# Decode attention: pages of latents by one indirect gather per group, 19 slots filled ahead, keys turned in pairs

### What does this kernel compute?

```python
# DEC_BATCH = 8, DEC_SEQ = 8, PAST_LEN = 4096, PAGE_SIZE = 128, MLA_HEADS = 8
# KV_LORA = 256, ROPE_DIM = 32, all float32; page_table (8, 32) is a permutation of pool pages
def _latent_attention(q_lat, q_rope, ckv, kr, q_pos, k_pos):
    scores = (jnp.einsum("bqhc,btc->bhqt", q_lat, ckv)
              + jnp.einsum("bqhr,btr->bhqt", q_rope, kr)).astype(jnp.float32) * MLA_SCALE
    mask = k_pos[None, :] <= q_pos[:, None]
    scores = jnp.where(mask, scores, NEG_INF)
    p = jax.nn.softmax(scores, axis=-1).astype(ckv.dtype)
    return jnp.einsum("bhqt,btc->bqhc", p, ckv)

def one_seq(args):                       # of _mla_sample, mapped over the 8 sequences
    pt, ql, qr, cn, kn = args
    ckv = jnp.concatenate([cache_ckv[layer, pt].reshape(past, KV_LORA), cn], axis=0)
    kr = jnp.concatenate([cache_kr[layer, pt].reshape(past, ROPE_DIM), kn], axis=0)
    return _latent_attention(ql[None], qr[None], ckv[None], kr[None], q_pos, k_pos)[0]
```

### What does the change do?

The latents' groups are gathered by GpSimd, one indirect DMA of 128 rows of 4 KB, each waiting for the landing of the gather four before it; all slots, now 19, are filled during `cross_prompt`. SyncE loads the rotary keys of the odd groups by page, GpSimd gathers those of the even ones. Keys and rotary keys are turned in pairs of groups, after an iteration those of n + 6 to n + 9. The buffer of the queries' rows moves to make room, and the stores of `new_mem_k` and `new_mem_v` go behind SyncE's loads in `cross_prompt`.

```diff
--- before.py
+++ after.py
@@ -907,7 +907,7 @@
 
 G = NPAGES // 4
 NG = DECB * G
-S, LAG, NAT, NSC, RAWR, PRE = 4, G, G + 10, G + 4, 8, 16
+S, LAG, AHEAD, NAT, NSC, RAWR, IN_FLIGHT = 4, G, 6, G + 11, G + 4, 8, 4
 
 
 def decode_space(nc, k, at):
@@ -919,13 +919,13 @@
     e["pages"], e["rows"] = m("p5_pages", [P, DECB * NPAGES], I32), m("p5_rows", [P, NG], I32)
     e["row_in"] = m("p5_row_in", [P, 1])
     e["raw_r"] = m("p5_rawr", [P, RAWR, 4 * ROPE])
-    e["q_rows"] = m("p5_q_rows", [P, 2, KVL // 32, H * DECS])
     e["end"] = k["top"] + 4 * QT * H * QK - 16 * NAT * KVL
     assert m.at <= e["end"]
     m = Map(nc, e["end"])
     e["raw_c"] = m("p5_rawc", [P, NAT, 4, KVL])
     e["raw_in"] = [k["sem"](f"p5_raw_in{j}") for j in range(NAT)]
     e["raw_r_in"] = [k["sem"](f"p5_raw_r_in{j}") for j in range(RAWR)]
+    e["q_rows"] = Map(nc, k["q_rows_at"])("p5_q_rows", [P, 2, KVL // 32, H * DECS])
     e["q_in"] = [k["sem"](f"p5_q_in{j}") for j in range(2)]
     e["keys_done"] = k["sem"]("p5_keys_done")
     m = Map(nc, k["keys_at"])
@@ -941,18 +941,18 @@
 def turn_key_group(dve, e, n):
 
     s = n % NAT
-    dve.wait_ge(e["raw_in"][s], 64 * (n // NAT + 1))
+    dve.wait_ge(e["raw_in"][s], 16 * (n // NAT + 1))
     return dve.transpose(e["kT"][:, key_slot(n)].rearrange("p a d w -> p (a d w)"),
                          e["raw_c"][:, s].rearrange("p a c -> p (a c)"))
 
 
 def turn_rotary(dve, e, n):
 
-    for x in range(n, n + S):
-        dve.wait_ge(e["raw_r_in"][x % RAWR], 16 * (x // RAWR + 1))
+    for x in (n, n + 1):
+        dve.wait_ge(e["raw_r_in"][x % RAWR], (64 if x % 2 else 16) * (x // RAWR + 1))
     s, x = n % RAWR, key_slot(n)
-    return dve.transpose(e["rT"][:, x:x + S].rearrange("p x a w -> p (x a w)"),
-                         e["raw_r"][:, s:s + S, :].rearrange("p x w -> p (x w)"))
+    return dve.transpose(e["rT"][:, x:x + 2].rearrange("p x a w -> p (x a w)"),
+                         e["raw_r"][:, s:s + 2, :].rearrange("p x w -> p (x w)"))
 
 
 def load_queries(sp, k, e, b):
@@ -961,15 +961,26 @@
         sp.dma_start(e["q_rows"][32 * i:32 * (i + 1), b % 2, :, :], k["q_kept"][b]).then_inc(e["q_in"][b % 2], 16)
 
 
-def load_pages(sp, a, e, regs, n):
-
-    s = n % NAT
+def gather_pages(nc, a, e, n):
+
+    x = n - IN_FLIGHT
+    if x >= 0:
+        nc.gpsimd.wait_ge(e["raw_in"][x % NAT], 16 * (x // NAT + 1))
+    rows_in = a["cache_ckv"].rearrange("o n (p a) c -> (o n p) (a c)", a=4)
+    nc.gpsimd.indirect_dma_start(e["raw_c"][:, n % NAT, :, :].rearrange("p a c -> p (a c)"), None, rows_in,
+                                 bass.IndirectOffsetOnAxis(e["rows"][:, n:n + 1], 0),
+                                 bounds_check=32 * a["cache_ckv"].shape[1] - 1).then_inc(e["raw_in"][n % NAT], 16)
+
+
+def load_rotary(sp, a, e, regs, n):
+
+    s = n % RAWR
     sp.load(regs, e["pages"][0:1, 4 * n:4 * n + 4])
     for j in range(4):
-        page = sp.snap(regs[j], min_val=0, max_val=a["cache_ckv"].shape[1] - 1)
-        sp.dma_start(e["raw_c"][32 * j:32 * (j + 1), s, :, :].rearrange("p a c -> p (a c)"),
-                     a["cache_ckv"][0, bass.ds(page, 1)].rearrange("o (p a) c -> (o p) (a c)", a=4)
-                     ).then_inc(e["raw_in"][s], 16)
+        page = sp.snap(regs[j], min_val=0, max_val=a["cache_kr"].shape[1] - 1)
+        sp.dma_start(e["raw_r"][32 * j:32 * (j + 1), s, :],
+                     a["cache_kr"][0, bass.ds(page, 1)].rearrange("o (p a) c -> (o p) (a c)", a=4)
+                     ).then_inc(e["raw_r_in"][s], 16)
 
 
 def gather_rotary(nc, a, e, n):
@@ -1024,9 +1035,6 @@
             sp.dma_start(e["row_in"][:, :], a["row_in"]).then_inc(pages_in, 16)
             sp.dma_start(w[1][:, :, :], a["w_mv"][0].rearrange("(t p) n -> p t n", p=P)).then_inc(w_got, 16)
             sp.dma_start(e["mask"][:, :, :], a["new_mask"]).then_inc(got, 16)
-            sp.wait_ge(kv_kept, 4)
-            sp.dma_start(a["new_mem_k"][0, 0].rearrange("(t p) h d -> p t (h d)", p=P), mkv[:, 0]).then_inc(out, 16)
-            sp.dma_start(a["new_mem_v"][0, 0].rearrange("(t p) h d -> p t (h d)", p=P), mkv[:, 1]).then_inc(out, 16)
             sp.wait_ge(pages_in, 32)
             regs = [sp.alloc_register(f"early_page{j}") for j in range(4)]
             sp.wait_ge(lat_kept, 1)
@@ -1034,11 +1042,14 @@
                 for z in range(4):
                     sp.dma_start(k["q_kept"][:, :, 4 * t + z, :].rearrange("b r w -> r b w"),
                                  qlat[32 * z:32 * (z + 1), t, :, :]).then_inc(q_stored, 16)
-            for n in range(PRE):
-                load_pages(sp, a, e, regs, n)
+            for n in range(1, RAWR, 2):
+                load_rotary(sp, a, e, regs, n)
             sp.wait_ge(q_stored, 16 * 4 * CT)
             for b in range(2):
                 load_queries(sp, k, e, b)
+            sp.wait_ge(kv_kept, 4)
+            sp.dma_start(a["new_mem_k"][0, 0].rearrange("(t p) h d -> p t (h d)", p=P), mkv[:, 0]).then_inc(out, 16)
+            sp.dma_start(a["new_mem_v"][0, 0].rearrange("(t p) h d -> p t (h d)", p=P), mkv[:, 1]).then_inc(out, 16)
             sp.wait_ge(got, 16)
             sp.wait_ge(out, 32)
 
@@ -1247,8 +1258,10 @@
                     dve.wait_ge(recd, n)
                     dve.tensor_scalar(pr[:, q, :], pr[:, q, :], rec[:, q:q + 1], None, ALU.mult).then_inc(normed, 1)
                 if n >= NU - 4 * S and n % 4 == 2:
-                    turn_key_group(dve, e, (n - NU + 4 * S) // 4)
-            turn_rotary(dve, e, 0).then_inc(e["keys_done"], 1)
+                    x = (n - NU + 4 * S) // 4
+                    turn_key_group(dve, e, x)
+                    if x % 2:
+                        turn_rotary(dve, e, x - 1).then_inc(e["keys_done"], 1)
 
         @block.gpsimd
         def _(pool):
@@ -1256,8 +1269,11 @@
                 pool.wait_ge(wh_done, KT + t + 1)
                 nc.gpsimd.tensor_tensor(wl[:, 1, t, :], w[1][:, t, :], f32(wh[:, 1, t, :]), ALU.subtract).then_inc(wv_low, 1)
             pool.wait_ge(rows_done, 1)
-            for n in range(RAWR):
+            for n in range(0, RAWR, 2):
                 gather_rotary(nc, a, e, n)
+            pool.wait_ge(kv_done, 4)
+            for n in range(NAT):
+                gather_pages(nc, a, e, n)
 
 
 X_EARLY = [(0, t) for t in range(3, KT)] + [(1, t) for t in range(KT - 1)] + [(0, t) for t in range(3)]
@@ -1350,17 +1366,15 @@
         @block.sync
         def _(sp):
             regs = [sp.alloc_register(f"page{j}") for j in range(4)]
-            for n in range(PRE, NG):
-                if n >= NAT:
-
-                    sp.wait_ge(pv_done, n - NAT + 1)
-                b = (n - 2) // G
-                if n % G == 2 and b < DECB:
+            for n in range(RAWR + 1, NG, 2):
+                sp.wait_ge(keys_done, (n - RAWR) // 2 + 1)
+                load_rotary(sp, a, e, regs, n)
+                b = n // G
+                if n % G == 3 and b >= 2:
 
                     sp.wait_ge(scored, (b - 1) * G // S)
                     load_queries(sp, k, e, b)
-                load_pages(sp, a, e, regs, n)
-                b, late_by = divmod(n - (NG - G - 4), 6)
+                b, late_by = divmod(n - (NG - G - 3), 6)
                 if 0 <= b < KV_EARLY and not late_by:
                     load_mem(sp, a, late["kv"][:, b], b, k["kv_early"][b])
             mid = list(range(KV_EARLY, KV_EARLY + KV_MID))
@@ -1400,7 +1414,7 @@
                 if 0 in part:
                     pe.wait_ge(q_in[b % 2], 64 * (b // 2 + 1))
                     pe.wait_ge(s_done, item(b, n % G))
-                    pe.wait_ge(keys_done, n // S + 1)
+                    pe.wait_ge(keys_done, n // 2 + 2)
                 for d in part:
                     for f in range(2):
                         for i in range(4):
@@ -1550,9 +1564,9 @@
             def keys(n):
 
                 if n >= 2 * S:
-                    dve.wait_ge(scored, n // S - 1)
-                for x in range(n, n + S):
-                    turn_key_group(dve, e, x)
+                    dve.wait_ge(scored, (n - 2 * S) // S + 1)
+                turn_key_group(dve, e, n)
+                turn_key_group(dve, e, n + 1)
                 turn_rotary(dve, e, n).then_inc(keys_done, 1)
 
             def keep_scores(n):
@@ -1641,8 +1655,9 @@
                     total(p // G)
                 for x in range(n, n + S):
                     keep_scores(x)
-                if n + 2 * S < NG:
-                    keys(n + 2 * S)
+                for x in (n + AHEAD, n + AHEAD + 2):
+                    if x < NG:
+                        keys(x)
             side(DECB - 1)
             for p in range(NG - G, NG, 2):
                 probs(p)
@@ -1667,9 +1682,15 @@
 
         @block.gpsimd
         def _(pool):
-            for n in range(RAWR, NG):
-                pool.wait_ge(keys_done, (n - RAWR) // S + 1)
-                gather_rotary(nc, a, e, n)
+            for n in range(-2 * S, NG, S):
```

(9 more changed lines are left out.)

### What does the profiler show before the change?

How to read it: one execution, slowest core, us unless ns; L and a number is a source line. 1 busy time by engine, 2 the same in 40 slices (tenths; PEclk the granted TensorE clock), 3 DMA queues, 4 the chain that set the end, 5 groups by cost and what they waited for, 6 DMA issues and landing times.

```text
span 1530.5 us, 26956 instructions
## 1 busy us (share of the span) xinstructions
PE 1449.7 (95%) x10632; PEld 1280.9 (84%) x10632; DVE 711.3 (46%) x1413; ACT 402.4 (26%) x988; POOL 400.4 (26%) x294
## 2 busy tenths in 40 slices
PE   7999999999968888978999999999999999999997
PEld 7998977777535565647999999999999999999885
DVE  3251367766745464533544441115533364019655
ACT  3322466663703223222111111112111121114100
POOL 3110066774022222102222222222222222226000
PEclk9999999999977899998999999999999999999999
DMA  5351020002645577685111211111111121113321
GB/s 211 123 218 34 1 84 1 1 1 70 200 125 137 144 202 187 148 336 143 45 42 42 50 48 47 44 42 48 43 49 42 42 49 42 42 45 108 111 92 60
DMA packets 108385, 133.93 MB, mean 88 GB/s; under 512 B 15042, under 2 KB 78338, under 8 KB 108260
## 3 DMA queue, kind: packets, MB, share of 16 engines
q1 hardware_dynamic: 106212, 128.01, 28.3%
q0 software_dynamic: 2048, 4.20, 1.1%
HBM read 115.94 MB, written 16.23 MB: 86 GB/s over the span
## 4 chain that ended last, share of the span: by engine, by line
PE 53%; DVE 0%; issue 0%; ACT 0%
PE ps L2044 47%; PE ps L2078 6%; PE ps L2064 1%; DVE p_h L2317 0%; DVE p_h L2314 0%; DVE p_stats L2300 0%; DVE p_h L2297 0%; PE ps L2055 0%; ACT p_rt L2124 0%; DVE p_mv L2303 0%; DVE p_rs L2307 0%; DVE p_ve L2305 0%
## 5 line engine op out<-in xcount | busy, mean ns | idle before, releaser
L2044 PE MATMUL ps<-p_xh,p_wh 128*128 128x352 f32 (+1 forms) x1152 | 377.1, 327 | 2.3 <-PEq L1759 2.3
L2044 PE MATMUL ps<-p_xh,p_wl 128*128 128x352 f32 (+1 forms) x1152 | 377.0, 327 | 0.0
L2044 PE MATMUL ps<-p_xl,p_wh 128*128 128x352 f32 (+1 forms) x1152 | 376.9, 327 | 0.0
L2132 POOL TENSOR_TENSOR p_wl<-p_wr,p_wh 128x512 fp32r<-128x512 f32 x116 | 161.9, 1412 | 518.5 <-DVE p_wh L2150 518.5
L2044 PEld LDWEIGHTS ps<-p_xh,p_wh 128*128 128x128 f32 x1152 | 216.8, 188 | 2.5 <-issue 2.5
L2044 PEld LDWEIGHTS ps<-p_xl,p_wh 128*128 128x128 f32 x1152 | 216.8, 188 | 0.0
L2044 PEld LDWEIGHTS ps<-p_xh,p_wl 128*128 128x128 f32 x1152 | 216.7, 188 | 0.0
L2150 DVE CAST p_wh<-p_wr 128x512 fp32r<-128x512 f32 x116 | 46.0, 431 | 338.6 <-ACT p_stage L2117 250.1
L2117 ACT ACTIVATE p_stage<-ps 128x384 f32<-128x384 f32 x168 | 79.5, 473 | 368.8 <-PE ps L2044 368.8
L904 POOL TENSOR_SCALAR p_pr<-p_pr,p_rec 128x896 f32<-128x896 f32 (+3 forms) x64 | 109.8, 1724 | 141.7 <-DVE p_rec L868 141.5
L1408 PE MATMUL ps<-p_kT,p_q_rows 32*64 32x256 f32 x2048 | 95.5, 455 | 35.2 <-DVE p_gmax L1568 12.6
(11 more groups left out here) (314 smaller groups left out, 2487.8 us busy)
## 6 DMA issues: line engine op xcount, KB each, us to landing
p_rawc<-cache_ckv SPq DMA_DIRECT2D x256, 128.0 KB, 2.9
p_wr<-w_in SPq DMA_DIRECT2D x104, 256.0 KB
x_kept<-p_xh SPq DMA_DIRECT2D x8, 544.0 KB
x_kept<-p_xl SPq DMA_DIRECT2D x8, 544.0 KB
p_xh<-x_kept SPq DMA_DIRECT2D x8, 544.0 KB, 6.9
p_xl<-x_kept SPq DMA_DIRECT2D x8, 544.0 KB, 10.4
p_xs<-x_prompt SPq DMA_DIRECT2D x8, 512.0 KB, 4.5
p_wr<-w_o SPq DMA_DIRECT2D x16, 256.0 KB
```

The source lines that it names most:

```text
L2044: last = pe.matmul(ps[:, g % 8, 0:tn], w[:, v % HL, kt % UK, :], x[:, kt, t0:t0 + tn], start=(kt == 0 and q == 0), stop=(kt == nk - 1 and ...
L2132: nc.gpsimd.tensor_tensor(wl[:, v % HL], wr[:, v % RAW], f32(wh[:, v % HL]), ALU.subtract).then_inc(wl_done, 1)
```

### How long did it take before?

| | |
|---|---|
| median of 3 runs | 1537.32 us (1533.35 to 1539.91) |
| the profiled execution | 1532.53 us, span 1530.5 us |
| TensorE busy | 1449.7 us (95%), mean granted clock 0.974 |
| VectorE, ScalarE, GpSimd busy | 711.3, 402.4, 400.4 us |
| score matmuls, first and last start | 436.0 and 647.4 us |
| key transposes, first and last start | 405.4 and 637.1 us |

### What did the forecast say?

TensorE should set the decode attention's time but waits, and its clock falls. Idle time 24 us plus clock 17 us make 41; some 32 taken, about 3 given back, 29 off 1537.3: 1508 us, range 1488 to 1538.

### Did it help?

Change in run time: +0.7%.

The changed kernel takes 1547.8 us in the median of 20 runs (1544.3 to 1552.7), the kernel before 1537.45 us (1530.9 to 1546.1). The ratio is 1.007 with a 95% interval of 1.0055 to 1.0085: 10 us slower. The profiled executions lie 15.1 us apart (spans of 1545.6 and 1530.5 us).

The account below looks back on a forecast made before the run.

Parts of the forecast that it names:

- a gather's 1.02 us: Decode attention: each gather keeps GpSimd about 1.02 us; 45 page and 28 rotary gathers in some 180 us leave it half idle.
- The 24 us of idle time before the score matmuls: Decode attention: of TensorE's 35.2 us idle before the score matmuls, 24 can go.
- VectorE's 55.8 us of waits for pages: Decode attention: VectorE stands still 55.8 us in 24 waits for pages; most of it should go.
- a smaller lead of the keys over the scores: Decode attention: keys turned two groups later; with the filling of three more slots, takes back about 3 us.
- 17 us from a clock that recovers: Decode attention: score matmuls at their median, 374 ns instead of the mean 455, would take 78.5 us, 17 less.
- filling three more slots ahead of the stage: Before the decode attention: with the smaller lead of the keys, takes back about 3 us.
- about 10 us of idle time at this place: Start of the decode attention: about 10 of the 35.2 us idle before score matmuls belongs there, not counted as gain.
- The way to a slower kernel that was named: Decode attention: GpSimd's one queue delivers groups later, one microsecond more wait in 16 iterations, about 1553 us; slower: chance 0.16.

### Why was the prediction wrong?

The prediction was 1508 us, 29 less than before, and 1488 to 1538; the kernel takes 1547.8, 10 more than before.

- **What holds the changed kernel up** is GpSimd's issuing of indirect gathers. While one gather follows another, TensorE's score matmuls, 128 pairs of short instructions an iteration, come at one to a few weight loads every 0.7 us instead of some thirty in a microsecond. Such slow stretches add up to 51.1 us in the decode attention of the changed kernel and 21.8 us in that of the kernel before; the score matmuls span 243.4 us instead of 211.4. With the same pages brought by SyncE, the rotary keys behind the eighth group left out and so no gathers, the kernel took 1482.3 us and the span was 176.8 us; with 73 gathers of 64 KB put back at the changed kernel's places it took 1558.4 us and the span was 253.2 us. That is 76 us for 73 gathers, a microsecond each; 54.2 us of it are slow stretches. With arithmetic of GpSimd at the same places instead, 1.56 us each, the kernel took 1484.0 us.
- **The step that failed**: the prediction counted a gather's 1.02 us as time of GpSimd alone, and since that would leave the engine idle half the time, as free. No term of the sum stood for what a gather does to TensorE, though the trace before held a sign of it: 21.8 us of slow stretches, and 49.6 us of "issue" before the score weight loads, in which TensorE waits for nothing that the profile names (without gathers 29.6 us of that are left). The 24 us of idle time before the score matmuls that the sum let go did not go: it rose from 35.2 to 42.4 us.
- **Right**: that most of VectorE's 55.8 us of waits for pages would go. All of it went. But this waiting was in part the cover of the gathers: before, a series of four gathers began while TensorE was held up by late keys, and of one such series in the trace only about 1.5 us at its end were slow; with the pages in time such a series falls on the scores. With pages by SyncE and all rotary gathers by GpSimd, 56 gathers as before, the slow stretches were 56.7 us instead of 21.8, and the kernel took 1547.5 us.
- **Right in its sign, too small**: that a smaller lead of the keys over the scores would take something back. TensorE waits 16.5 us for keys in eight waits. With the lead alone put back to eight groups the kernel took 1543.6 us, and its ratio to the kernel before fell from 1.007 to 1.0004: 4 us by the medians, 10 by the ratios, where lead and filling together were put at 3.
- **Wrong in its sign**: 17 us from a clock that recovers. A score matmul took 455 ns in the mean before and 479 after. In one slow stretch TensorE ran four matmuls from 505.4 to 507.9 us at a granted clock of 1.00; from 508.0 to 514.7 us the clock was 0.50, the lower of its two levels, 1.2 GHz, and a score matmul took up to 682 ns. Without gathers the granted clock stayed at 1.00 from 460 to 560 us.
- **Small, and outweighed**: that filling three more slots ahead of the stage would cost something. The prompt's cross-attention, beside which they are filled, runs from 384.5 to 426.3 us before and from 386.7 to 429.0 after, about half a microsecond longer. Though it ends 2.7 us later, the stage begins 5.3 us earlier, because TensorE's wait before the first score falls from 9.7 to 1.7 us; the prediction had set aside about 10 us of idle time at this place as staying.
- **The way to a slower kernel that was named**, a late delivery by one queue with four gathers in flight, did not happen: VectorE never waited for a page. It ended slower by another way.

The sum as the two traces have it: 5.3 us earlier, 32.0 us more between the first and the last score, and 11.1 us less from the last values to the merge (42.7 to 31.6 us; a wait of 5.6 us for `cache_mem_v` is gone there), for which the prediction had no term: 15.6 us, for 15.1 between the spans.

### What carries over to other kernels?

An indirect gather of GpSimd is not free because GpSimd is idle: beside a stage of many short TensorE instructions each one cost about a microsecond here, whether it fetched 16 or 64 KB, and the changed kernel's slow stretches, most of them with gathers of 512 KB, are of the same size (51.1 us, against 56.0 and 54.2). Look first at where a series of gathers falls: on the short matmuls, or on time in which TensorE waits for something else. Loads that SyncE issues, with the page's address in a register, left no slow stretch; but the run that shows it leaves rotary keys out, and a complete kernel without gathers in this stage was not run. When a change takes waits away, look what ran under their cover.

### What was not expected of the hardware?

- In the changed kernel's series of six gathers, 54 to 56 weight loads went out at full pace from the first gather on before the slow stretch began, in all ten of them, as if TensorE lived from a stock that is not refilled. A fixed stock it is not: with the pages loaded by SyncE and all rotary keys gathered, in the ten series from 495 us on, it was by turns 9 or 10 weight loads, where the scores had begun before the series, and 41 to 45. The values pass kept its 16 weight loads in 1.49 us beside gathers, and its matmuls their median of 379 ns; but in the changed kernel none of its weight loads falls on the fourth or a later gather of a series, so whether it would be slowed there is not shown.
- SyncE, too, stepped at about 0.7 us in the slow stretch looked at (its instructions in the trace start at 506.1, 506.8, 507.5 and 508.2 us), and a matmul itself took its usual 371 to 374 ns there until the clock fell. So it seems not to be TensorE's array that is held up, but the flow of instructions to more than one engine.
- It is not the fetch of instruction blocks alone, as far as the trace tells: packets of 16384 bytes for instructions ran at 500.2 to 501.3 and from 511.4 us, none in the slow stretch between 504.7 and 509.7. In five of the eleven slow stretches that belong to series of five or six gathers one such packet did run, for about 1 us of more than 4. The Trainium skill, "Runtime: NRT & Kernel Launch", section "Instruction fetch mechanics", says that the sequencer fetches blocks of 16 KiB ahead while the current one is executed, which mostly hides them; the packets agree in size and took 0.9 to 1.4 us each. What in the chip is shared between a gather's issue and the instruction flow stays open.
- A gather of 32 rows kept GpSimd 0.92 us, one of 128 rows 1.02 us: nearly all of it is fixed. The Trainium skill, "DMA: Bandwidth & Descriptors", section "SWDGE vs HWDGE vs iDMA", says that GpSimd computes the descriptors in software; that alone would have let one expect more of a difference between 32 and 128 rows than the trace has.
